# A gated recurrence without GpSimd and its scans by halves; the first expert's tokens by rank counts

### What does this kernel compute?

```python
def rglru(u, w_a, b_a, w_x, b_x, lam, reverse):
    r = sigmoid(einsum(u, w_a) + b_a)
    i = sigmoid(einsum(u, w_x) + b_x)
    log_a = 8.0 * r * log_sigmoid(lam)
    a = exp(log_a)
    bterm = sqrt(-expm1(2.0 * log_a)) * (i * u)
    return associative_scan(a, bterm, reverse=reverse)      # h[t] = a[t] * h[t-1] + bterm[t]

def second_block(x, ...):
    p = rmsnorm_2(x, norm1_g) @ w_in                        # lru_x | lru_gate | four_in, 512 each
    c = centred_depthwise_conv(lru_x, conv_w, conv_b)
    y_lru = gelu(lru_gate) * (rglru(c, forward) + rglru(c, backward))
    x = x + concat(y_lru, fourier_mix(four_in)) @ w_out
    h = rmsnorm_2(x, norm2_g)
    aff = softmax(h @ w_router)                             # 256 tokens x 16 experts
    gate, idx = top_k(aff.T, 32)
    for e in range(16):
        xin = h[idx[e]]
        out[idx[e]] += gate[e] * ((silu(xin @ w_gate[e]) * (xin @ w_up[e])) @ w_down[e])
    return rmsnorm_2(x + out, normf_g)
```

### What was edited?

- The product of the input gate and the convolution goes from GpSimd to VectorE, GpSimd's share of one weight split goes to VectorE, and the square of `a` goes from VectorE to ScalarE. The scans, the gating and the low parts run in two halves of the features, with separate semaphores.
- One of the two late slices of `w_in` (`win2` 4) is loaded and split during the last feed-forward stage, into buffers that the memory tokens had. The first expert load no longer waits for `fo1`, and goes ahead of two `w_out` loads.
- The places of expert 0's tokens come from the count of larger affinities per token (ties by order). The four rounds, the transpose `slt` and the count `cum` for the experts after it run behind expert 0's first pieces.
- PSUM banks of `lg`, `fa`, `aft` and `slt` change, `s0` is new, and the dummy matmuls `keep_warm` go from 8, 2 and 3 to 3.

```diff
-        for key in mix_slots[:NW2 - 2] + LATE + mix_slots[NW2 - 2:]:
+        for key in mix_slots[:NW2 - 4] + LATE[:1] + mix_slots[NW2 - 4:NW2 - 2] + LATE[1:] + mix_slots[NW2 - 2:]:
...
-                return slot(3 + LATE.index(key))
+                return (flat(memhat), slot(4))[LATE.index(key)]
...
# SyncE
+                if f == 3:
+                    sp.wait_ge(memT_done, 2)
+                    late_load(0)
...
             sp.wait_ge(gu_used, NFFN * NCH)
-            for i, key in enumerate(LATE):
-                sp.dma_start(...).then_inc(late_loaded[i], 16)
+            late_load(1)
             sp.wait_ge(dn_used, NFFN * NCH - 1)
             mix_loads(NMLA + 8, NMLA + 9)
-            mix_loads(NMLA + 5, NMLA + 7)
             for i in range(12):
-                if i in (0, 1):
-                    sp.wait_ge(tile_done, done(f"fo{2 * i + 1}"))
+                if i == 1:
+                    mix_loads(NMLA + 5, NMLA + 7)
+                    sp.wait_ge(tile_done, done("fo3"))
...
# TensorE
+            begin("s0")
             pe.wait_ge(r_aff, 1)
+            for t in range(TT):
+                ins = pe.transpose(tbank("s0")[:, t * P:(t + 1) * P], aff[:, t, 0:1].broadcast_to([P, P]), ident)
+            end(ins)
+            begin("aft")
             for t in range(TT):
                 ins = pe.transpose(tbank("aft")[0:NE, t * P:(t + 1) * P], aff[:, t, :], ident)
             end(ins)
             rows_back(1, 0)
             rows_back(1, 1)
-            keep_warm(WARM[0])
-            ... (slt, keep_warm, cum, keep_warm)
+            keep_warm(WARM)
...
                     ins.then_inc(moe_used, 1)
+                    if q is None and i in (1, 2):
+                        (chosen, counted)[i - 1]()
...
# ScalarE
                     ins = act.activation(a_[:, i, :], r_[:, i, :], ACT.Exp, scale=lam8[:, 4 * dr + i:4 * dr + i + 1])
-            link(ins)
-            for dr in range(2):
-                r_, i_, a_, b_ = lru_bufs(dr)
+                link(ins)
+                act.activation(flat(b_), flat(a_), ACT.Square).then_inc(l_sq, 1)
...
# VectorE
             for i in range(CT):
                 evac(f"fa{i}", fab[:, i, :])
-            recurrence(0)
-            recurrence(1)
-            ...
+            scaled_input(0)
+            scaled_input(1)
+            dve.wait_ge(l_mul, 2)
+            four_lows(0, 2)
+            scans(0, 0)
+            scans(1, 0)
+            gated_half(0)
+            four_lows(2, 4)
+            scans(0, 1)
+            low_half(0)
+            split_mix(("wout2", WOUT2[2]))
+            scans(1, 1)
+            gated_half(1)
+            low_half(1)
             split_mix(("wout2", WOUT2[3]))
...
+            def first_places():
+                s0, junk = tbank("s0")[:, 0:T], flat(xe)
+                dve.wait_ge(low_ready, 1)
+                dve.wait_ge(tile_done, done("s0"))
+                for t in range(TT):
+                    own, same = aff[:, t, 0:1], small[:, 48 + t:49 + t]
+                    dve.scalar_tensor_tensor(out=junk[:, t * P:(t + 1) * P], in0=s0[:, t * P:(t + 1) * P], scalar=own, in1=low_mask,
+                                             op0=ALU.is_equal, op1=ALU.mult, accum_out=same).then_inc(rank_part, 1)
+                dve.wait_ge(rank_part, 1)
+                dve.tensor_scalar(flat(sge), s0, aff[:, 0, 0:1], small[:, 48:49], ALU.is_gt, ALU.add,
+                                  accum_out=slot_rows[:, 0, 0:1]).then_inc(rank_part, 1)
+                dve.wait_ge(rank_part, 2)
+                dve.tensor_scalar(junk[:, 0:P], s0[:, 0:P], aff[:, 1, 0:1], small[:, 49:50], ALU.is_ge, ALU.add,
+                                  accum_out=small[:, 50:51]).then_inc(rank_part, 1)
+                dve.wait_ge(rank_part, 4)
+                dve.tensor_scalar(junk[:, P:T], s0[:, P:T], aff[:, 1, 0:1], small[:, 50:51], ALU.is_gt, ALU.add,
+                                  accum_out=slot_rows[:, 1, 0:1]).then_inc(dve_out, 1)
...
+            first_places()
+            dve.wait_ge(*out_of("s0"))
             onehot(0)
+            best(0)
...
+            for r in range(1, CAP // 8):
+                best(r)
...
+            places()
+            dve.wait_ge(*out_of("cum"))
             expert(0, before=False)
...
# GpSimd
-            for dr in range(2):
-                i_ = lru_bufs(dr)[1]
-                pool.wait_ge(*out_of(f"li{dr}3"))
-                pool.tensor_tensor(flat(i_), flat(i_), flat(conv), ALU.mult).then_inc(l_ic, 1)
...
-            split_mix(("wout2", WOUT2[2]))
```

More of the change, by code:

```diff
@@ L62 @@
 RING = 9
-WARM = (8, 2, 3)
+WARM = 3
 NJ = P // CAP
@@ L335, in program @@
         l_ic = sem("l_ic")
+        l_sq = sem("l_sq")
+        l_mul = sem("l_mul")
+        l_scan = sem("l_scan")
+        l_sum = sem("l_sum")
         late_loaded = [sem("late_loaded0"), sem("late_loaded1")]
@@ L343, in program @@
         tri_ready = sem("tri_ready")
+        low_ready = sem("low_ready")
+        rank_part = sem("rank_part")
         r_work = sem("r_work")
@@ L507, in program @@
                     g += 1
-        for nm in [f"{w}{i}" for w in ("lg", "fa") for i in range(CT)]:
-            plan(nm, g % 8, "dve")
-            g += 1
+        for i in range(CT):
+            plan(f"lg{i}", 4 + i, "dve")
+        for i in range(CT):
+            plan(f"fa{i}", i, "dve")
         for i in range(CT):
@@ L517, in program @@
         plan("xr1", 5, "act")
-        plan("aft", 1, "dve")
+        plan("s0", 3, "dve")
+        plan("aft", 0, "dve")
         plan("xr2", 6, "act")
         plan("xr3", 7, "act")
-        plan("slt", 2, "dve")
+        plan("slt", 3, "dve")
         plan("cum", 3, "dve")
@@ L588, in program @@
             elif what == "win2":
-                home = [("ring", 0), ("ring", 1), ("ffn", 0), ("arena", 12320), ("ring", 2), ("ring", 5)][key[1]]
+                home = [("ring", 0), ("ring", 1), ("ffn", 0), ("arena", 12320), ("mem", 0), ("ring", 5)][key[1]]
             elif what == "wout2":
@@ L628, in mix_hi_part @@
             kind, i = hi_home[split_no[key]]
-            return ffnbuf if kind == "ffn" else slot(i) if kind == "ring" else view(i, SLOT)
+            return ffnbuf if kind == "ffn" else flat(memT) if kind == "mem" else slot(i) if kind == "ring" else view(i, SLOT)
         def view(off, n):
@@ L707, in program @@
         pe_T = v3(E0 + 392, TT, P)
-        work = view(E0 + 136, T)
+        work = rrow
         parts = view(E0 + 136, T)
@@ L711, in program @@
         tri = view(E0 + 392, P)
+        low_mask = rrow[:, 0:P]
         normf = view(E0 + 648, D)
@@ L768, in dn_load, with late_load @@
                 sp.dma_start(slot(3 * b + 2).rearrange("p (j n) -> p j n", j=2), src).then_inc(dn_ready[b], 16)
+            def late_load(i):
+                key = LATE[i]
+                sp.dma_start(mslot(key).rearrange("p (k n) -> p k n", k=KD), w8(A["w_in_2"], key[1] * CW, CW)).then_inc(late_loaded[i], 16)
             def ffn_loads(f):
@@ L861, in _ @@
             sp.wait_ge(gu_used, NFFN * NCH)
-            for i, key in enumerate(LATE):
-                sp.dma_start(mslot(key).rearrange("p (k n) -> p k n", k=KD), w8(A["w_in_2"], key[1] * CW, CW)).then_inc(late_loaded[i], 16)
+            late_load(1)
             sp.wait_ge(dn_used, NFFN * NCH - 1)
             mix_loads(NMLA + 8, NMLA + 9)
-            mix_loads(NMLA + 5, NMLA + 7)
             for i in range(12):
-                if i in (0, 1):
-                    sp.wait_ge(tile_done, done(f"fo{2 * i + 1}"))
+                if i == 1:
+                    mix_loads(NMLA + 5, NMLA + 7)
+                    sp.wait_ge(tile_done, done("fo3"))
                 if i == 2:
@@ L1509, in _ @@
                 end(ins)
+            pe.wait_ge(*out_of("lg3"))
             project_out()
@@ L1540, in keep_warm @@
                 for _ in range(n):
-                    pe.matmul(bank(0)[:, 0:P], ident, ident, start=True, stop=True)
+                    pe.matmul(bank(2)[:, 0:P], ident, ident, start=True, stop=True)
             begin("lo")
@@ L1565, in _, with chosen, counted @@
             rows_back(1, 1)
-            keep_warm(WARM[0])
[L1567 to L1580, removed]
+            keep_warm(WARM)
             for i in range(4):
                 pe.wait_ge(*out_of(f"xr{i}"))
+            def chosen():
+                begin("slt")
+                pe.wait_ge(r_work, 1)
+                for t in range(TT):
+                    ins = pe.transpose(tbank("slt")[:, t * NE:(t + 1) * NE], work[0:NE, t * P:(t + 1) * P],
+                                       ident[0:NE, 0:NE])
+                end(ins)
+            def counted():
+                begin("cum")
+                pe.wait_ge(tri_ready, 1)
+                pe.wait_ge(*out_of("slt"))
+                for i, (t, m, of) in enumerate(((0, tri, 0), (1, ones, 0), (1, tri, 1))):
+                    ins = pe.matmul(tbank("cum")[:, t * NE:(t + 1) * NE], m, mask[:, of, :], start=(i == 0), stop=(i != 1),
```

(82 more changed lines are left out.)

### Where does the old version spend its time?

How to read it: one execution, slowest core, us unless ns; L and a number is a source line. 1 busy time by engine, 2 the same in 40 slices (tenths; PEclk the granted TensorE clock), 3 DMA queues, 4 the chain that set the end, 5 groups by cost and what they waited for, 6 DMA issues and landing times.

```text
span 2107.5 us, 30805 instructions
## 1 busy us (share of the span) xinstructions
PE 1830.4 (87%) x13322; PEld 1358.1 (64%) x13322; DVE 811.3 (38%) x937; ACT 598.6 (28%) x703; POOL 147.3 (7%) x149
## 2 busy tenths in 40 slices
PE   9999999999999999999999986677777667677776
PEld 8999997999999997699999731222222112122221
DVE  7755556765665564766659500000000000000000
ACT  6333546533433355644337300000000000000001
POOL 4200011400000000220002100000000000000000
PEclk9999999999999999999999998897787888879788
DMA  8555452555565454065557999999999999999998
GB/s 272 180 179 172 152 190 98 172 186 193 180 201 192 154 176 138 28 204 186 179 197 246 389 421 429 428 428 429 428 429 429 428 428 428 428 429 428 428 428 346
DMA packets 182536, 603.69 MB, mean 286 GB/s; under 512 B 11952, under 2 KB 139440, under 8 KB 158016
## 3 DMA queue, kind: packets, MB, share of 16 engines
q1 hardware_dynamic: 180560, 601.43, 73.6%
q10 hardware_dynamic: 1648, 0.70, 0.1%
q0 software_dynamic: 256, 0.52, 0.1%
HBM read 601.58 MB, written 1.05 MB: 286 GB/s over the span
## 4 chain that ended last, share of the span: by engine, by line
PE 57%; DMA 37%; DVE 3%; ACT 1%; issue 1%; SPq 0%; ACTq 0%; POOL 0%; DVEq 0%; POOLq 0%
PE ps L1060 21%; DMA bulk<-in_w_up 19%; PE ps L1074 12%; DMA bulk<-in_w_down 8%; DMA bulk<-in_w_gate 8%; PE ps L1237 3%; PE ps L1631 3%; DMA keep<-in_w_up 2%; PE ps L1026 2%; PE ps L1657 2%; PE ps L1131 1%; PE ps L1130 1%; PE ps L1132 1%; PE ps L1140 1%; PE ps L1142 1%; PE ps L1254 1%
## 5 line engine op out<-in xcount | busy, mean ns | idle before, releaser
L1060 PE MATMUL ps<-part,part 128*128 128x256 f32 x3840 | 460.1, 280 | 0.2 <-DVE part L2223 0.2
L1060 PEld LDWEIGHTS ps<-part,part 128*128 128x128 f32 x3840 | 455.5, 188 | 0.6 <-DVE part L2223 0.4
L1631 PE MATMUL ps<-bulk 128*32 128x512 f32 x1616 | 245.6, 738 | 151.2 <-DMA bulk<-in_w_up 95.7
L2223 DVE TENSOR_TENSOR part<-bulk,part 128x2048 fp32r<-128x2048 f32 x88 | 203.1, 2350 | 223.5 <-ACT part L1723 223.4
L1631 PEld LDWEIGHTS ps<-bulk 128*32 128x32 f32 x1616 | 49.5, 123 | 333.8 <-issue 130.7
L1074 PE MATMUL ps<-part,part 128*128 128x256 f32 x2112 | 255.5, 280 | 0.0
L1074 PEld LDWEIGHTS ps<-part,part 128*128 128x128 f32 x2112 | 251.8, 188 | 0.0
L1723 ACT ACTIVATE part<-bulk 128x2048 fp32r<-128x2048 f32 x86 | 160.4, 1913 | 229.4 <-DMA bulk<-in_ffn_w_up 229.4
L2806 DVE TENSOR_TENSOR keep<-keep,ps 128x512 f32<-128x512 f32 x16 | 11.0, 688 | 535.0 <-PE ps L1631 535.0
L1657 PE MATMUL ps<-bulk,keep 128*32 128x512 f32 x784 | 114.2, 718 | 24.8 <-DMA bulk<-in_w_down 24.3
L2232 DVE TENSOR_TENSOR part<-bulk,part 128x2048 fp32r<-128x2048 f32 x45 | 105.3, 2356 | 47.2 <-ACT part L1738 47.2
(11 more groups left out here) (314 smaller groups left out, 2245.5 us busy)
## 6 DMA issues: line engine op xcount, KB each, us to landing
bulk<-in_w_gate SPq DMA_DIRECT2D x53, 2048.0 KB, 40.7
bulk<-in_w_up SPq DMA_DIRECT2D x48, 2048.0 KB, 39.7
bulk<-in_w_down SPq DMA_DIRECT2D x48, 2048.0 KB, 40.0
bulk<-in_ffn_w_gate SPq DMA_DIRECT2D x44, 1024.0 KB, 5.4
bulk<-in_ffn_w_up SPq DMA_DIRECT2D x44, 1024.0 KB, 8.0
bulk<-in_ffn_w_down SPq DMA_DIRECT2D x44, 1024.0 KB, 5.3
keep<-in_w_up SPq DMA_DIRECT2D x16, 2048.0 KB, 40.6
keep<-in_w_down SPq DMA_DIRECT2D x15, 2048.0 KB, 40.6
```

Source lines behind the costliest of these rows:

```text
L1060: ins = pe.matmul(y, w_, x_, start=(k == m == 0), stop=(k == KD - 1 and m == 2))
L1631: ins = pe.matmul(ps[j * CAP:(j + 1) * CAP, half, :], xe[:, k, :], w[:, kk, j * HALF:(j + 1) * HALF], start=(k == 0), stop=(k == KD - 1))
L2223: dve.tensor_tensor(hi(slot(3 * b + i)), slot(3 * b + i), as32(w_hi(f, b, i)), ALU.subtract).then_inc(gu_split, 1)
```

### How long did it take before?

| | |
|---|---|
| profiled execution | 2109.34 us, span 2107.5 us, mean granted TensorE clock 0.93 |
| median of 3 runs | 2110.42 us (2109.78 to 2110.66) |
| TensorE busy | 1830.4 us, 87% |
| VectorE busy | 811.3 us, 38% |
| ScalarE busy | 598.6 us, 28% |
| GpSimd busy | 147.3 us, 7% |
| bytes read from HBM | 601.58 MB, 286 GB/s over the span |
| chain that ended last | TensorE 57%, DMA 37%, VectorE 3%, ScalarE 1% |

### What was expected?

The kernel was taken as bound by its expert weight stream (2,048 KB loads at 428 GB/s); 2.2 + 1.0 us from the full ring plus 1.5 us at the projection gave 4.7 us less: 2105.7 us, range 2103.0 to 2109.0.

### What happened to the run time?

About level: a run takes 0.19% less time than it did.

The changed kernel took 2106.08 us (median of 19 runs, 2104.49 to 2108.09), the kernel before 2109.96 us in the same rounds (19 runs, 2108.78 to 2112.31). The ratio is 0.9981, with a 95% interval of 0.9975 to 0.9987: faster by 3.9 us, 0.19%.

What follows compares the result with a forecast made beforehand.

Steps and rivals of the forecast that it cites:

- Where the holes are: Stream windows before the first wide buffer's release: 0.95 and 1.1 us lost at 1168 and 1176, 2.2 and 1.0 at 1200 and 1208.
- The size of the two terms: Stream ahead of the experts: 2.2 + 1.0 us gained from the full ring, 1.5 of the 2.0 us at the output projection.
- Buffers that are never all full: Eleven wide buffers before expert 0: release about 5 us sooner, eleventh load still in flight, so the stream runs through.
- The routing: Between final gate weights and expert 0's gather: two transposes (0.4 us), four small vector operations (about 1.5 us); 3 us gained.
- The projection: Mixer's output projection, waiting 1.2 us for VectorE's low parts: one split fewer and no GpSimd beside it, 1.5 to 2.4 us sooner.
- The hole before 1157 us: Idle transfers before the output projection: the hole stays, because load 2 still waits for the last gate tile.
- the early load: First expert load (load 0), issued earlier: merely moves work from one idle stretch to another.
- The step that failed: From stream to kernel end: the 4.7 us of filled stream holes taken as the whole gain in time.
- The other side: Last feed-forward stage: moved split (1.9 us ScalarE, 2.3 us VectorE) and longer VectorE list stall TensorE, 2115 us; slower by over 0.2%: 0.04.

### Why was the prediction right, and which step of it failed?

The main cause of the 3.9 us: the stream of expert weights runs at 428 GB/s from 1224 us to near its end in both kernels, and the change filled the stretches where it had run slower or dry just before. Between 1160 and 1224 us the changed kernel moved 27.26 MB instead of 25.18, which is 4.9 us of stream. Either part alone gave its own share: the routing part 2.8 us of stream and 2.5 us of time, the rest 1.9 and 1.7 us.

- **Where the holes are.** The prediction counted 0.95 and 1.1 us while the output projection ran, and 2.2 and 1.0 us where all eleven wide buffers were full and waited for expert 0's first piece. Right: the windows of 8 us from 1168, 1176, 1200 and 1208 us went from 378, 369, 313 and 377 to 424, 424, 414 and 428 GB/s. With the routing part alone the first two stayed and the last two closed; with all but the routing part it was the other way round.
- **The size of the two terms.** It took 3.2 us from the full buffers and 1.5 us at the projection. By the same windows it was 2.8 and 1.9 us. Both terms are off, one each way, and that their sum, 4.7 us, fits so well is in part luck.
- **Buffers that are never all full.** It said that the first wide buffer would be given back some 5 us sooner and that the eleventh load would then still be under way, so that the gain is the holes and not the 5 to 6 us of the compute path. Right: the first piece ended at about 1200.8 us instead of 1205.7. With that piece multiplied ahead of the gather the buffer came free 1.7 us sooner still, and the stream was no further (2106.7 us); with three dummy matmuls ahead of the gather, 2.81 us in all, it came free 2.5 us later, and the stream lost 2.6 us (2108.0 us).
- **The routing.** It took about 1.5 us for "four small vector operations" that count expert 0's places, and 3 us for the gain. There are five such operations, and they took 1.9 us (1194.14 to 1196.06). The gather began 3.54 us after the final gate weights instead of 6.62: 3.1 us.
- **The projection.** It read a wait of 1.2 us for VectorE at the projection and forecast that the projection would come 1.5 to 2.4 us sooner, by "one split fewer and no GpSimd beside it". The size is right: relative to the issue of the third expert load (load 2) the projection starts 1.9 us sooner. These are two waits of TensorE for VectorE, 1.2 us there and 0.7 us just ahead of the Fourier tile before it, and both are gone; the prediction had counted only the first. The reason given is not shown, and in part wrong. With GpSimd's work put back the projection started just as soon, though the fold (two vector operations of the Fourier transform) then took 2.86 and 2.77 instead of 0.68 and 0.69 us; with the split put back it did too. VectorE's new list has idle time of 1.70, 0.38 and 1.60 us between 1150 and 1157 us, ahead of that stretch, which takes up either. Whether the new list alone would do is open. What GpSimd's absence does bring comes later: two scans take 1.26 instead of 2.35 us, the low parts of the recurrence's second half are ready 1.2 us sooner, and the window at 1176 us has 424 instead of 367 GB/s.
- **The hole before 1157 us, and the early load.** It said that both stay without effect. Right: load 2 went out at 1157.46 us against 1157.40, and with the old load order the kernel took 2105.5 us, no more than the changed kernel.
- **The step that failed: the sum was taken straight from the stream to the end.** "4.7 us" is what the stream won, 4.9 by its bytes. The time fell by 3.9 us, and the profiled execution by 3.2. The profile shows two places where part of it went. The first is early in the experts' stage, where the loads landed later than the bytes would have it. Counted back from the last w_up piece, TensorE met the same load 5.69 us sooner than before at 1249 us (1249.28 against 1254.97), only 4.30 us sooner at 1354 us (1353.55 against 1357.85) and 4.18 us sooner at 2073 us, while the bytes stayed 2.1 MB ahead from 1224 to 2072 us. Three other traces show such a slip: with the routing part alone from 3.39 to 2.12 us, with GpSimd's work put back from 2.82 to 1.25, with the old load order from 6.66 to 5.11. With all but the routing part there is none (1.82 and 1.83), and in the remaining two kernels it is 0.5 and 0.6 us. No run shows why. The second place is the end. From expert 15's last w_up piece to the last combine TensorE needed 22.48 us instead of 21.51. Its clock was 0.53 and 0.62 of full in the windows from 2074 and 2078 us, the dummy matmuls that it runs there (six records in the trace) took 4.15 us instead of 2.74, and behind them nothing waited for a transfer any more. The eight traces sort by this: in two (the changed kernel, and the one without the routing part) the dummies took 4.15 and 3.79 us and this stretch 22.5 and 23.0 us; in the other six they took 2.74 us and the stretch 21.5 us. The prediction had looked at the beginning of the stream only. How often the slip and the slow tail come among the timed runs is not known, so the 0.7 us between the profile's 3.2 and the median's 3.9, and the 1.0 us between the median and the stream's 4.9, are not accounted for run by run. A kernel without these dummies was not tried.
- **The other side.** It feared that the split moved into the last feed-forward stage would stall TensorE. It did not: the second block's first tiles (lx) began at 1116.09 us against 1116.08.

The forecast of 2105.7 us was 0.4 us off the median of 2106.08 us, and that is closer than its gain was: it started from 2110.42 us, and the kernel before took 2109.96 us beside the changed one, so 4.7 us were forecast and 3.9 came. It gave 0.57 to faster by over 0.2% and 0.39 to within 0.2%; the change ended at 0.19%, just inside the band that it held less likely, with an interval that has the 0.2% inside.

### What carries over to other kernels?

In front of a stage that is bound by its loads, count bytes and not busy time: list the windows ahead of it against the rate that it reaches, and a shorter compute path is worth only the holes it fills. There are two gates, when the prefetched buffers are full and when the first is given back. Here, once the release came before the prefetched loads were all in, a still shorter path brought nothing (one kernel, 1.7 us sooner). Look at the other end too: a few us gained on the stream show up in full only if the loads land as much sooner as the bytes do, and if what runs behind the last load is not itself the limit.

### What did the runs show of the hardware?

- **VectorE beside GpSimd.** Operations of VectorE whose two inputs both lie in SBUF slowed down while GpSimd ran a two-input operation: two scans from 1.26 to 2.35 us, the first instruction of the Fourier fold from 0.68 to 2.86 us. A subtraction with one input in PSUM did not: 0.74 us for two beside GpSimd, 0.75 us without it. The Trainium skill, "SBUF — State Buffer", section "Who interferes with whom", says that a VectorE instruction with two SBUF inputs contends with a GpSimd instruction that reads SBUF, and that one with at most one SBUF input, outside the 2-port perf modes, does not. The traces of both kernels agree, with the numbers above.
- **TensorE's clock at the end.** In the changed kernel TensorE had waited 2.97 us for a load before its last w_up piece, and the stretch after it ran partly at the lower of the two levels (1.2 GHz; the windows give 0.53 and 0.62 of 2.4 GHz). The same instructions took 4.15 instead of 2.74 us. The wait alone does not decide it: in two other kernels TensorE had waited the same 2.97 us before this piece, and the dummies took 2.74 us. The end of this stage varies by 1.0 to 1.5 us with the clock that it meets (21.5 us in six traces, 22.5 and 23.0 us in two). The Trainium skill, "TensorE: Matmul & The Clock Gate", section "What's actually happening", says that the clock gate passes half or all of the pulses; the windows' 0.53 and 0.62 are then averages over both levels.
- **Landing against bytes.** A lead in bytes need not arrive as a lead in whole loads. The stream of 2 MB loads kept its 428 GB/s and its lead in bytes, yet in four of the seven traces other than that of the kernel before, the lead with which TensorE met its loads fell by 1.3 to 1.6 us between about 1250 and 1357 us. In the other three it fell by 0.6 us or less. Neither the cause nor how often this comes is shown.
